# Moving the last 16 of 48 modulation pieces from the first stage into the expert sort of layer 0

## The chip, the cores and the metric

One core of a Trainium2 chip runs the whole program in one launch. The metric is the device time of one execution in microseconds (us). Five engines work side by side, each through its own list of instructions: TensorE (PE, with its weight loads PEld), VectorE (DVE), ScalarE (ACT), GpSimd (POOL) and SyncE (SP). They meet only at semaphores. SP issues nearly all transfers, in the order of its list; the transfers themselves run on the core's 16 DMA engines.

## What is computed

Two layers over 1024 latent tokens and 256 context tokens of width 1024. Layer 0 mixes with retention and a convolution, layer 1 with latent attention; each then has an expert-choice mixture of 16 experts. Shift, scale and gate of every sub-layer come from a modulation, a product of two vectors (of latent and of context) with a 1024 x 6144 matrix per layer:

```
silu_c, silu_cc = jax.nn.silu(c), jax.nn.silu(c_ctx)
for l in range(DEPTH):
    mod_x = (silu_c @ mod_w[l] + mod_b[l])[:, None, :]
    mod_c = silu_cc @ mod_w[l] + mod_b[l]
    sh1, sc1, g1, sh2, sc2, g2 = jnp.split(mod_x, 6, axis=-1)
    hx = ada_modulate(x, norm1_g[l], sh1, sc1)
    ...
    x = x + g1 * ox
    hx = ada_modulate(x, norm2_g[l], sh2, sc2)
    x = x + g2 * ec_moe(hx, router_w[l], moe_w_gate[l], moe_w_up[l], moe_w_down[l])

def ec_moe(h, router_w, w_gate, w_up, w_down):
    aff = jax.nn.softmax(jnp.einsum('bnd,de->bne', h, router_w), axis=-1)
    gates, idx = lax.top_k(aff.transpose(0, 2, 1), cap)      # 128 tokens of 1024 per expert
```

## The kernel before

**Modulation.** The two layers' matrices are laid out as six chunks of 2048 columns, three per layer, and a chunk as 8 pieces of 128 x 2048 (1 MB), one for each 128 rows of the contraction: 48 pieces. Chunk 3 holds layer 1's SH1 and SC1, chunk 4 its G1 and SH2, chunk 5 its SC2 and G2. PE multiplies a piece with four matmuls of 32 x 512 into one PSUM bank (`modulate`, L439), DVE adds the bias when a chunk is complete (`modulated`, L680), and SP stores the row to `mod_d` in HBM, from where the later stages read it.

**The stages** follow one another, and each is a block: it ends when every engine, SP too, has come to the end of its list, and the next begins behind a barrier. They are `front` (modulation, first norm, input projection), `retention`, `mixer_out` of layer 0 (output projection, second norm, routing, top-k), `experts` of layer 0, then attention, `mixer_out` and `experts` of layer 1.

**`front`** runs 70 steps, 7 column chunks of the input projection times 10 token tiles. A step is 24 matmuls of 128 x 512 on PE (`products`, L473, two halves of 12). In steps 10 to 49 PE multiplies one modulation piece behind the second half (`f.MODS = 40`). In steps 1 to 40 it then transposes the tile of the step before (`turn`, L173). ACT takes each step's sum out of PSUM (`evacuate`, L571, L573, L575); from step 20 on these writes to `fr_work` mark the steps, and the first by L575 belongs to step 50. ACT casts the weights of the next half chunk to a high part (L545, `high_w`) and DVE subtracts to get the low part (L664, `low_w`); for the second half of a chunk the buffer comes free with the first half of the last step of the chunk before. DVE also rotates tiles (L700 to L705) and does the 124 taps of the convolution (L715, L719), two per step up to step 40 and four per step after it. SP loads projection and modulation pieces into the same two buffers, `fr_raw`.

**`mixer_out`** of layer 0 keeps the output weights in two SBUF tiles, `w_high` and `w_low`. After the last tile DVE finds the 128 best tokens per expert in 16 rounds of max, index and replace (`Routing.sort`, L1670 to L1675). PE turns the tables (`Routing.turn`, L1711, L1714), DVE makes the index tables (L1686 to L1703), and POOL issues the gather of the first expert's tokens (`Routing.tokens`, L1721, L1726). Meanwhile SP has stored the last `h_d` tile (L1237) and issued the first expert's weights, 12 halves of 1 MB (`Routing.weights`, L1619). SP's list ends with a wait for a small load, `mo_off`.

**`experts`** starts with ACT casting halves 0 to 3 (L1934) and PE turning idle matrices (L181), then the gathered tokens.

Of the kernel before, what the change touches and what calls it, by code (L numbers as in the profile page):

```python
# [22 lines left out]
F32 = mybir.dt.float32  # L23
# [6 lines left out]
P = 128  # L30
# [95 lines left out]
def settle(eng, g):  # L126


    eng.sem_inc(g.tick, 1)
# [81 lines left out]
class Front:  # L211


    STEPS = EVC * NT
    MODS = 40

    def __init__(self):
        order = [(2 * c + b, "w", 10 * (c - 1) + (8 if c == 1 and b == 0 else 3 if b == 0 else 9))
# [34 lines left out]
def front(nc, io, g, conv):  # L253
    with ExitStack() as st:
# [66 lines left out]
        with nc.Block() as block:  # L321
            @block.sync
            def _(sp):
                def load_x(t):
                    if t >= 2:
                        sp.wait_ge(scaled, t)
                    sp.dma_start(x[t % 2], rows(io["tok"], t)).then_inc(x_in[t % 2], 16)

                def load_bias(n):
                    for s in range(2):  # L330
                        sp.dma_start(bias[s:P:32, :], io["mod_b"][4 * n:4 * n + 4, :]).then_inc(bias_in, 16)

                def store_mod(n):
                    sp.wait_ge(row_set, n + 1)
                    for s in range(2):
                        dst = io["mod_d"][s, n * 4 * BANK:(n + 1) * 4 * BANK].rearrange("(q n) -> q n", q=4)
                        sp.dma_start(dst, row[s:P:32, :]).then_inc(mod_out, 16)

                def load_raw(i):
                    n, kind, _ = f.pieces[i]  # L340
                    if i >= 2:
                        last, last_kind, _ = f.pieces[i - 2]
                        if last_kind == "w":
                            sp.wait_ge(lo_set, last + 1)
                        else:
                            sp.wait_ge(mod_read, last + 1)
                    if kind == "w":
                        src = rows(io["ev_w_in"], n // 2)[:, n % 2 * 4 * BANK:(n % 2 + 1) * 4 * BANK]
                    else:
                        src = rows(io["mod_w"], KD + n)  # L350
                    sp.dma_start(raw[i % 2][:, :], src).then_inc(raw_in[i % 2], 16)

                def load_cs(s):
                    last = before(ROPED, s)
                    if last is not None:
                        sp.wait_ge(rope, ropes(last))
                    sp.dma_start(cs[s % 2], rows(io["rope_ret"], s % NT)).then_inc(cs_in[s % 2], 16)

                def store(src, part, s, done):
                    for r in record(s % NT):  # L360
                        sp.dma_start(rows(io["rec_d"], r)[:, part * HALF:(part + 1) * HALF], src).then_inc(done, 16)

                sp.dma_start(cc[:, :], io["cc"]).then_inc(c_in, 16)
                sp.dma_start(gain_row, io["norm1_g"][0:1, :]).then_inc(gain_in, 16)
                sp.dma_start(g.ident[:, :], io["ident_d"]).then_inc(g.ident_in, 16)
                for k in range(KD):
                    sp.dma_start(g0[k], rows(io["mod_w"], k)).then_inc(g0_in[k], 16)
                sp.wait_ge(c_zero, 2)
                load_bias(0)
                load_x(0)  # L370
                load_raw(0)
                load_x(1)
                load_raw(1)
                store_mod(0)
                load_x(2)
                sp.wait_ge(mod_out, 32)
                load_bias(1)
                sp.dma_start(arow[1], mod_row(io["mod_d"], 1, 0, SC1)).then_inc(rows_in, 16)
                sp.dma_start(brow[1], mod_row(io["mod_d"], 1, 0, SH1)).then_inc(rows_in, 16)
                sp.dma_start(taps[:, :], io["conv_w"]).then_inc(small_in, 16)  # L380
                sp.dma_start(tapb[:, :], io["conv_b"]).then_inc(small_in, 16)
                for s in range(f.STEPS + 3):
                    if s < 2:
                        load_raw(s + 2)
                    if s + 3 < NT:
                        load_x(s + 3)
                    for i in f.loads(s):
                        if i >= 4:
                            load_raw(i)
                    if s - 1 in RAW_STORES:  # L390
                        c = chunk(s - 1)
                        sp.wait_ge(evac, s - 2 * NT)
                        store(qk[(s - 1) % 2], {3: R_K, 4: R_V, 5: R_GF, 6: R_GB}[c], s - 1, qk_out[(s - 1) % 2])
                    if s - 2 in RP_STORES:
                        sp.wait_ge(rope, ropes(s - 2))
                        store(rp[s % 2], R_K, s - 2, rp_out[s % 2])
                    if s - 2 in QK:
                        sp.wait_ge(turn_copied, s - 1)
                        store(turned_to[s % 2], R_QT if chunk(s - 2) == 2 else R_KT, s - 2, turned_out[s % 2])
                    if s + 1 in ROPED:  # L400
                        load_cs(s + 1)
                    if s >= 2 * NT - 2 and s % 8 == 2 and s <= f.MODS + NT:
                        n = (s - NT) // 8
                        store_mod(n)
                        if n < 5:
                            load_bias(n + 1)
                for b in range(2):
                    sp.wait_ge(qk_out[b], stored(RAW_STORES, f.STEPS - 2 + b))
                    sp.wait_ge(rp_out[b], stored(RP_STORES, f.STEPS - 2 + b))
                    sp.wait_ge(turned_out[b], stored(QK, f.STEPS - 2 + b))  # L410
                sp.wait_ge(mod_out, 32 * 6)

            @block.gpsimd
            def _(pool):
# [717 lines left out]
def mixer_out(nc, io, g, layer):  # L1132
# [8 lines left out]
    with ExitStack() as st:  # L1141
# [8 lines left out]
        y = carve(D)  # L1150
        aT = carve(D)
        ret = [carve(HALF) for b in range(2)]
        w_high, w_low = tile("w_high", [P, WOUT], F32R), tile("w_low", [P, WOUT], F32R)
        mix_high, mix_low = ([tile(f"{n}{b}", [P, D], F32R) for b in range(2)] for n in ("mix_high", "mix_low"))
        ssq, ms, nmax, esum, rsm, ssq_end = (tile(n, [P, 1]) for n in ("ssq", "ms", "nmax", "esum", "rsm", "ssq_end"))
        rstd = [tile(f"rstd{b}", [P, 1]) for b in range(2)]
        ex, aff, logit = tile("ex", [P, NE]), tile("aff", [P, NE]), tile("logit", [P, NE])
# [23 lines left out]

        affT_clear = sem("affT_clear")
        ro = Routing(nc, io, g, layer, tile, sem)
        END = nt - 1

        def ends(a):
# [11 lines left out]
        with nc.Block(no_gpsimd_drain=True) as block:  # L1198
            @block.sync
            def _(sp):  # L1200
# [46 lines left out]
                            load_x(At(0, b))  # L1247
                sp.dma_start(sq, io["norm2_g"][layer].partition_broadcast(P)).then_inc(gain_in, 16)
                ro.offsets(sp)
                run(sp, step, nt // 2, 0, XT // 2 - 1)  # L1250
                for b in range(2):
                    sp.wait_ge(x_out[b], 16 * (nt // 2 + 1))
                    settle(sp, g)
                    sp.wait_ge(h_out[b], 16 * (nt // 2 + 1))
                    settle(sp, g)
                sp.wait_ge(affT_set, nt)
                ro.weights(sp)
                sp.wait_ge(ro.off_in, 16)

            @block.tensor  # L1260
            def _(pe):
# [105 lines left out]
                turn_idle(nc, g, 6, 24)  # L1367
                for t in range(nt):
                    step(At(t // 2, t % 2))
                ro.turn(pe)  # L1370

            @block.vector
# [109 lines left out]
            def _(pool):  # L1482
                def step(a):
# [13 lines left out]
                    settle(pool, g)  # L1497
                    nc.gpsimd.tensor_tensor(rstd[a.b][:, :], ms[:, :], g.mhalf[:, 0:1], ALU.pow).then_inc(root, 1)
                nc.gpsimd.memset(g.affT[:, :], -1.0).then_inc(affT_clear, 1)
                run(pool, step, nt // 2, 1, nt // 2 - 1)  # L1500
                for b in range(2):
                    pool.wait_ge(h_out[b], 16 * (nt // 2 + 1))
                    settle(pool, g)
                ro.tokens(pool)

            @block.scalar
            def _(act):
# [100 lines left out]
                for t in range(nt):  # L1608
                    step(At(t // 2, t % 2))
                act.wait_ge(affT_set, nt)  # L1610
        sem.release()


# [9 lines left out]
def load_later(sp, io, g, part):  # L1623

    w = KD * (QL + KVL + ROPE)
    if part == 0:
        for j in range(4):
            c = slice(j * w // 4, (j + 1) * w // 4)
            sp.dma_start(g.ring[:, c], io["od_w_in"][:, c]).then_inc(g.later_in[j], 16)
        sp.dma_start(g.ring[:, w:w + D], io["norm1_g"][1].partition_broadcast(P)).then_inc(g.later_rows_in, 16)  # L1630
    else:
        for m, which in enumerate((SC1, SH1)):
            for s in range(2):
                a = g.later_rows + (2 * s + m) * D
                sp.dma_start(g.ring[:, a:a + D], mod_row(io["mod_d"], s, 1, which)).then_inc(g.later_rows_in, 16)


class Routing:
# [448 lines left out]
class Heads:  # L2087
# [39 lines left out]
    def tile(self, slot):  # L2127

        n = slot - KEYT
        return n if 0 <= n < self.BATCHES * KEYT else None  # L2130
# [895 lines left out]
```

## Time and profile before

| | |
|---|---|
| median of 3 runs | 3079.29 us (3076.08 to 3084.25) |
| the profiled execution: its time / span of its trace | 3077.75 us / 3075.9 us |
| mean granted TensorE clock | 0.966 of full speed |
| PE / DVE / ACT / POOL busy | 92% / 69% / 51% / 24% of the span |
| `front` | from 0 to about 501 us |
| sort and what follows it in `mixer_out` of layer 0 | 802 to 845 us |

A row of the timeline gives start, duration, engine, line, operation, what it writes and reads and how many instructions were merged; in brackets how long the engine had been idle before and what released it. SPq rows are DMA issues: their duration is that of the issue, not of the transfer. The time from issue to landing is given apart.

### The profile page before, as it was taken

The numbers are of one execution on the slowest core, as the hardware profiler recorded it, in microseconds if no ns is written. First come the engines' busy times: TensorE is split into PE (matmuls) and PEld (weight loads), VectorE is DVE, ScalarE is ACT, GpSimd is POOL, SyncE is SP. The second block draws the span as 40 slices with busy tenths as digits, with TensorE's granted clock in tenths as the row PEclk, the third lists the DMA queues.
The fourth block names the chain that finished last, engine by engine and source line by source line (L and its number), as shares of the span: only waits on it lengthen the run. The fifth ranks groups of instructions, "written<-read, shape, count | busy, mean of one in ns | idle before, by whom it ended". The sixth has DMA issues, their size and how long they took to land. (4 is left out here: it accounts for less than half of the span.)

```text
span 3075.9 us, 47738 instructions
## 1 busy us (share of the span) xinstructions
PE 2839.5 (92%) x16908; PEld 2284.8 (74%) x16908; DVE 2124.6 (69%) x2559; ACT 1563.6 (51%) x2208; POOL 731.9 (24%) x1245
## 2 busy tenths in 40 slices
PE   7999997779499999999987989999998949999998
PEld 4766686768377777777767878888887838888887
DVE  4576753844677776776755457777765489999997
ACT  3212113532165555555544456677674237777775
POOL 1000001820011121221205765656620001111111
PEclk9999998989799999999998999999999969999999
DMA  6367724444567887887862000000012479999995
GB/s 242 130 212 246 250 98 191 145 146 154 221 229 292 292 297 291 301 299 298 303 213 81 18 10 25 17 20 16 8 67 103 144 307 383 396 392 393 397 398 186
DMA packets 129838, 631.43 MB, mean 205 GB/s; under 512 B 14913, under 2 KB 29377, under 8 KB 70946
## 3 DMA queue, kind: packets, MB, share of 16 engines
q1 hardware_dynamic: 117410, 591.86, 50.8%
q0 software_dynamic: 12288, 37.75, 4.9%
q8 instruction: 81, 1.33, 0.2%
q14 instruction: 59, 0.48, 0.0%
HBM read 563.40 MB, written 66.16 MB: 205 GB/s over the span
## 5 line engine op out<-in xcount | busy, mean ns | idle before, releaser
L2005 DVE TENSOR_TENSOR ex_wlo<-ring,ex_whi 128x2048 fp32r<-128x2048 f32 x384 | 877.4, 2290 | 216.3 <-ACT ex_whi L1934 211.9
L1934 ACT CAST ex_whi<-ring 128x2048 fp32r<-128x2048 f32 x384 | 727.6, 1904 | 295.3 <-PE psum L1899 208.9
L1899 PE MATMUL psum<-ex_whi,ex_xh 128*128 128x512 f32 x1024 | 404.5, 395 | 4.4 <-DVE ex_xl L2019 4.4
L1899 PE MATMUL psum<-ex_whi,ex_xl 128*128 128x512 f32 x1024 | 400.0, 391 | 0.0
L1899 PE MATMUL psum<-ex_wlo,ex_xh 128*128 128x512 f32 x1024 | 399.3, 390 | 0.0
L1899 PEld LDWEIGHTS psum<-ex_whi,ex_xh 128*128 128x128 f32 x1024 | 192.5, 188 | 49.9 <-issue 11.4
L473 PE MATMUL psum<-fr_whi,fr_hh 128*128 128x512 f32 x560 | 223.6, 401 | 3.9 <-DVE fr_hl L658 2.5
L1899 PEld LDWEIGHTS psum<-ex_whi,ex_xl 128*128 128x128 f32 x1024 | 192.7, 188 | 41.0
L1899 PEld LDWEIGHTS psum<-ex_wlo,ex_xh 128*128 128x128 f32 x1024 | 192.8, 188 | 38.8
L473 PE MATMUL psum<-fr_wlo,fr_hh 128*128 128x512 f32 x560 | 217.9, 391 | 0.7 <-DVE fr_wlo L664 0.7
L473 PE MATMUL psum<-fr_whi,fr_hl 128*128 128x512 f32 x560 | 217.9, 391 | 0.0
L1899 PE MATMUL psum<-ex_whi,ex_hh 128*128 128x512 f32 x512 | 209.4, 409 | 0.0
L1899 PE MATMUL psum<-ex_whi,ex_hl 128*128 128x512 f32 x512 | 200.7, 392 | 0.0
L1899 PE MATMUL psum<-ex_wlo,ex_hh 128*128 128x512 f32 x512 | 200.0, 391 | 0.0
L719 DVE SCALAR_TENSOR_TENSOR conv_y<-conv_u,fr_taps,conv_y 128x1295 f32<-128x1295 f32 x120 | 180.0, 1560 | 0.0
L1802 POOL DMA_INDIRECT x_d<-ex_yc,idx_s x16 | 25.7, 1604 | 606.0 <-DVE ex_yc L2047 606.0
L1802 POOL DMA_INDIRECT out_x<-ring,idx_x x16 | 52.3, 3271 | 479.9 <-DVE ring L2040 479.9
L2392 PE MATMUL psum<-la_kh,la_qh 128*128 128x512 f32 (+1 forms) x384 | 146.9, 386 | 0.1
L2695 DVE TENSOR_TENSOR la_pTl<-psum,la_pTh 128x512 fp32r<-128x512 f32 x160 | 110.1, 688 | 48.5 <-ACT la_pTh L2544 44.1
L2392 PE MATMUL psum<-la_kl,la_qh 128*128 128x512 f32 (+1 forms) x384 | 137.1, 357 | 0.0
L473 PEld LDWEIGHTS psum<-fr_whi,fr_hh 128*128 128x128 f32 x560 | 105.4, 189 | 31.8 <-ACT fr_work L573 5.9
L2670 DVE COPY la_taken<-psum 128x448 f32<-128x448 f32 (+2 forms) x146 | 94.5, 647 | 46.3 <-PE psum L2382 27.8
(316 smaller groups left out, 6050.8 us busy)
## 6 DMA issues: line engine op xcount, KB each, us to landing
ring<-in_moe_w SPq DMA_DIRECT2D x384, 1024.0 KB, 8.5
fr_raw<-in_mod_w SPq DMA_DIRECT2D x40, 1024.0 KB, 5.5
rec_d<-fr_work SPq DMA_DIRECT2D x72, 256.0 KB, 5.9
fr_raw<-in_ev_w_in SPq DMA_DIRECT2D x14, 1024.0 KB, 5.8
ring<-rec_d SPq DMA_DIRECT2D x10, 1024.0 KB, 15.4
h_d<-ring SPq DMA_DIRECT2D x18, 512.0 KB, 3.0
fr_arena<-in_mod_w SPq DMA_DIRECT2D x8, 1024.0 KB, 11.8
ring<-mod_d SPq DMA_DIRECT2D x15, 512.0 KB, 7.5
```

The lines of the kernel that those rows point to most:

```text
L473: last = nc.tensor.matmul(g.psum[:, bank(s), :], pairs[n][0][t][:, 4 * b + k, :], pairs[n][1][m % 3][:, k, :], start=(b == 0 and i == 0), ...
L719: nc.vector.scalar_tensor_tensor(conv.y[:, j, :], us, w, conv.y[:, j, :], ALU.mult, ALU.add).then_inc(conv_set[j], 1)
L1802: pool.indirect_dma_start(dst, bass.IndirectOffsetOnAxis(ap=idx[:, e:e + 1], axis=0), src[:, :], None, compute_op=ALU.add).then_inc(done, 16)
L1899: last = nc.tensor.matmul(g.psum[:, 2 + i % 2, :], x[:, 4 * b + k, :], w[n][:, k, :], start=(b == 0 and k == 0 and first == 0), stop=(b == ...
L1934: nc.scalar.copy(whi[m % RING][:, :, :], slot(i)[:, 4 * b:4 * b + 4, :]).then_inc(hi_set, 1)
L2005: nc.vector.tensor_tensor(wlo[n][:, :, :], slot(i)[:, 4 * b:4 * b + 4, :], whi[n][:, :, :].bitcast(F32), ALU.subtract).then_inc(lo_set, 1)
L2392: last = nc.tensor.matmul(score_bank(n, c), q, k[s][:, m, k0:k1], start=(i == 0), stop=(i == len(products) - 1))
L2670: nc.vector.tensor_copy(taken[:, s % 3, c], g.psum[:, bank(s), c]).then_inc(out_set, 1)
L2695: nc.vector.tensor_tensor(pTl[tile % 2][:, :], g.psum[:, turn_bank(tile), :], pTh[tile % 2][:, :].bitcast(F32), ALU.subtract).then_inc(pl_ ...
```

## The change

`f.MODS` falls from 40 to 24: the pieces of chunks 4 and 5 leave steps 34 to 49 of `front`, and with them their loads, two bias loads, two `modulated` and two stores. A new class `Rest` does these 16 pieces in `mixer_out` of layer 0. SP loads `cc` and the biases near the start of the stage. When the last output product is done, it loads ten pieces into the place of `w_high` and `w_low`, then six more, each as PE has read the piece that was in the slot, then the first expert's weights, and last it stores the two rows and waits until they have landed. PE multiplies the 16 pieces before it turns the sort's tables. ACT makes the SiLU and copies two banks out, POOL adds the biases. Cut to its core:

```diff
@@ class Front
-    MODS = 40
+    MODS = 24
@@ mixer_out: SP
                 ro.offsets(sp)
+                if even:
+                    rest.vectors(sp)
                 run(sp, step, nt // 2, 0, XT // 2 - 1)
+                if even:
+                    sp.wait_ge(summed, nt + 2)
+                    for j in range(rest.SLOTS):
+                        rest.load(sp, j)
                 for b in range(2):
                     sp.wait_ge(x_out[b], 16 * (nt // 2 + 1))
                     settle(sp, g)
                     sp.wait_ge(h_out[b], 16 * (nt // 2 + 1))
                     settle(sp, g)
                 sp.wait_ge(affT_set, nt)
+                if even:
+                    for j in range(rest.SLOTS, rest.PIECES):
+                        rest.load(sp, j)
                 ro.weights(sp)
+                if even:
+                    rest.store(sp)
                 sp.wait_ge(ro.off_in, 16)
@@ mixer_out: PE
                 for t in range(nt):
                     step(At(t // 2, t % 2))
+                if even:
+                    pe.wait_ge(y_set, END + 1)
+                    rest.products(pe)
                 ro.turn(pe)
@@ mixer_out: POOL
                 nc.gpsimd.memset(g.affT[:, :], -1.0).then_inc(affT_clear, 1)
+                if even:
+                    rest.clear(pool)
                 run(pool, step, nt // 2, 1, nt // 2 - 1)
                 for b in range(2):
                     pool.wait_ge(h_out[b], 16 * (nt // 2 + 1))
                     settle(pool, g)
+                if even:
+                    rest.add(pool)
                 ro.tokens(pool)
@@ mixer_out: ACT
                 act.wait_ge(affT_set, nt)
+                if even:
+                    rest.silu(act)
+                    rest.take(act)
@@ new
+class Rest:
+    SLOTS = 10
+    FIRST = 1 + Front.MODS // KD
+    CHUNKS = 6 - FIRST
+    PIECES = CHUNKS * KD
+    def load(self, sp, j):
+        if j >= self.SLOTS:
+            sp.wait_ge(self.read, j - self.SLOTS + 1)
+        sp.dma_start(self.w[j % self.SLOTS][:, :], rows(self.io["mod_w"], KD * self.FIRST + j)
+                     ).then_inc(self.w_in[j % self.SLOTS], 16)
+    def store(self, sp):
+        for n in range(self.CHUNKS):
+            sp.wait_ge(self.summed, n + 1)
+            a = (self.FIRST + n) * 4 * BANK
+            for s in range(2):
+                dst = self.io["mod_d"][s, a:a + 4 * BANK].rearrange("(q n) -> q n", q=4)
+                sp.dma_start(dst, self.row[n][s:P:32, :]).then_inc(self.stored, 16)
+        sp.wait_ge(self.stored, 32 * self.CHUNKS)
+    def add(self, pool):
+        for n in range(self.CHUNKS):
+            pool.wait_ge(self.taken, n + 1)
+            pool.wait_ge(self.bias_in, 32 * self.CHUNKS)
+            self.nc.gpsimd.tensor_tensor(self.row[n], self.row[n], self.bias[n], ALU.add).then_inc(self.summed, 1)
+    def take(self, act):
+        for n in range(self.CHUNKS):
+            act.wait_ge(self.read, KD * (n + 1))
+            self.nc.scalar.copy(self.row[n], self.g.psum[:, 2 + n, :]).then_inc(self.taken, 1)
+    def products(self, pe):
+        pe.wait_ge(self.c_set, 1)
+        for j in range(self.PIECES):
+            n, k = divmod(j, KD)
+            pe.wait_ge(self.w_in[j % self.SLOTS], 16 * (j // self.SLOTS + 1))
+            for q in range(4):
+                last = self.nc.tensor.matmul(...)
+            last.then_inc(self.read, 1)
```

In `front`, PE's list loses one row in each of 16 steps. This is the first of them, in step 34, between the products of that step and the transposes of the tile before (the code line is `modulate`'s):

```order
 L473 MATMUL psum<-fr_wlo,fr_hh_53 128x512
 L473 MATMUL psum<-fr_whi,fr_hl_63 128x512
-L439 MATMUL psum<-fr_raw,fr_sc 32x512 x4
 L173 MATMUL psum<-ident,fr_work 128x128 x4
 L473 MATMUL psum<-fr_whi,fr_hh_54 128x512
```

Nothing takes its place: the next step's products follow directly on the transposes, and from step 41 on, on the products of the step before.

At the end of `mixer_out`, SP's list before holds the last stores of `x_d` and `h_d`, the expert's weights and then the end of the block and the first loads of `experts`:

```order
L1237 DMA h_d<-ring 128x1024
L1234 DMA x_d<-ring 128x1024
L1237 DMA h_d<-ring 128x1024
L1619 DMA ring<-in_moe_w 128x2048 x12
L1198 UNCONDITIONAL_BRANCH
L1768 UNCONDITIONAL_BRANCH
L1770 DMA ring<-mod_d 128x1024
L1775 DMA ex_growc<-mod_d 32x256 x4
```

The same place in the changed kernel, from the tenth piece on (`rest_w_5628` is the last slot, `rest_w_5619` the first one used again; L1643 are the expert's weights, L1704 the stores of the two rows, two transfers for each chunk):

```order
L1695 DMA rest_w_5628<-in_mod_w 128x2048
L1695 DMA rest_w_5619<-in_mod_w 128x2048
L1695 DMA rest_w_5620<-in_mod_w 128x2048
L1695 DMA rest_w_5621<-in_mod_w 128x2048
L1695 DMA rest_w_5622<-in_mod_w 128x2048
L1695 DMA rest_w_5623<-in_mod_w 128x2048
L1695 DMA rest_w_5624<-in_mod_w 128x2048
L1643 DMA ring<-in_moe_w 128x2048 x12
L1704 DMA mod_d<-ring 4x512 x4
L1201 UNCONDITIONAL_BRANCH
L1870 UNCONDITIONAL_BRANCH
L1872 DMA ring<-mod_d 128x1024
```

Sixteen 1 MB loads now stand ahead of the 12 MB of weights, and four small stores, which SP waits for, behind them, before the block's end.

PE's list at the same place, before (the last router product and transpose of `mixer_out`, the sort's tables, and the idle turns of `experts`):

```order
L1301 MATMUL psum<-router,ring 128x16 x4
L1323 MATMUL psum<-ident,mo_aff 16x128
L1711 MATMUL psum<-ident,mo_rank 128x48 x2
L1714 MATMUL psum<-ident,mo_four 128x16 x2
L1198 UNCONDITIONAL_BRANCH
L1827 UNCONDITIONAL_BRANCH
L181 MATMUL psum<-ident 128x128 x20
```

And of the changed kernel, from the fourteenth of the 16 pieces on:

```order
L1734 MATMUL psum<-rest_w_5622,ring 32x512 x4
L1734 MATMUL psum<-rest_w_5623,ring 32x512 x4
L1734 MATMUL psum<-rest_w_5624,ring 32x512 x4
L1813 MATMUL psum<-ident,mo_rank 128x48 x2
L1816 MATMUL psum<-ident,mo_four 128x16 x2
L1201 UNCONDITIONAL_BRANCH
L1929 UNCONDITIONAL_BRANCH
L181 MATMUL psum<-ident 128x128 x20
```

The turn of the sort's tables now stands behind the products of all 16 pieces.

## Rows read from the trace of the kernel before

**Rows 1.** The page: the span, and each engine's busy time (share) and instructions.
```profile
span 3075.9 us, 47738 instructions
PE 2839.5 (92%) x16908; PEld 2284.8 (74%) x16908; DVE 2124.6 (69%) x2559; ACT 1563.6 (51%) x2208; POOL 731.9 (24%) x1245
```
**Rows 2.** Timeline of ACT: evacuations of steps 34, 35, 42, 48 to 50, 52, 53.
```profile
282.32 0.60 ACT L571 ACTIVATE fr_work<-psum 128x512 f32<-128x512 f32 x1 [4.90 <-PE psum L473]
289.39 0.60 ACT L571 ACTIVATE fr_work<-psum 128x512 f32<-128x512 f32 x1 [4.90 <-PE psum L473]
...
339.08 0.59 ACT L573 COPY fr_work<-psum 128x512 f32<-128x512 f32 x1 [6.08 <-PE psum L473]
...
379.80 0.59 ACT L573 COPY fr_work<-psum 128x512 f32<-128x512 f32 x1 [6.08 <-PE psum L473]
...
386.47 0.59 ACT L573 COPY fr_work<-psum 128x512 f32<-128x512 f32 x1 [0.76 <-PE psum L473]
...
393.51 0.60 ACT L575 ACTIVATE fr_work<-psum 128x512 f32<-128x512 f32 x1 [4.23 <-PE psum L473]
...
404.39 0.60 ACT L575 ACTIVATE fr_work<-psum 128x512 f32<-128x512 f32 x1 [4.84 <-PE psum L473]
...
409.83 0.60 ACT L575 ACTIVATE fr_work<-psum 128x512 f32<-128x512 f32 x1 [3.04 <-PE psum L473]
```
**Rows 3.** Timeline of PE: the turns in steps 8, 9 and 10.
```profile
102.20 0.38 PE L173 MATMUL psum<-ident,conv_y 128*128 128x128 f32 x2
...
107.93 0.38 PE L173 MATMUL psum<-ident,conv_y 128*128 128x128 f32 x2
...
114.74 0.44 PE L173 MATMUL psum<-ident,conv_y 128*128 128x128 f32 x2
```
**Rows 4.** Timeline of DVE: 24 taps, then the low part for step 50.
```profile
343.71 35.56 DVE L719 SCALAR_TENSOR_TENSOR conv_y<-conv_u,fr_taps,conv_y 128x1295 f32<-128x1295 f32 x24
385.75 2.29 DVE L664 TENSOR_TENSOR fr_wlo<-fr_raw,fr_whi 128x2048 fp32r<-128x2048 f32 x1 [6.48 <-ACT fr_whi L545]
```
**Rows 5.** End of `mixer_out` and start of `experts`, timeline of all engines.
```profile
802.16 0.33 SPq L1237 DMA_DIRECT2D h_d<-ring  x1
...
804.93 8.02 SPq L1619 DMA_DIRECT2D ring<-in_moe_w  x12
...
839.30 0.45 PE L1711 MATMUL psum<-ident,mo_rank 48*128 48x48 f32 x2 [38.08 <-DVE mo_four L1682]
...
843.77 0.89 POOL L1726 DMA_INDIRECT xc<-h_d,idx_c  x1 [0.30 <-issue]
845.47 0.33 SPq L1770 DMA_DIRECT2D ring<-mod_d  x1
```
**Rows 6.** Windows: length, busy of PE, PEld, DVE, ACT, POOL, PE's clock, DMA share, GB/s.
```profile
810.00:815.00 5.00, 0.00 (x0) 0.00 (x0) 4.76 (x12) 0.00 (x0) 0.00 (x0) 0.50 1.01 424
```
**Rows 7.** The expert weights' issues from 800 us: times to landing, and the twelfth issue.
```profile
DMA to landing us min/median/max: 5.1/13.9/26.6
...
L1619 SPq DMA_DIRECT2D ring<-in_moe_w x1: 2048/2048/2048, 810.9 to 810.9; - x1
```
**Rows 8.** A load of 0.5 KB behind nine of 512 KB: its issue and landing.
```profile
L1654 SPq DMA_DIRECT2D mo_off<-in_ctx_off x1: 492/492/492, 642.3 to 642.3; - x1
DMA to landing us min/median/max: 11.9/11.9/11.9
```
**Rows 9.** The end of `retention`: POOL's last sum, SP's last store, the next stage's first load; that store's landing.
```profile
629.02 1.26 POOL L1035 TENSOR_TENSOR conv_u<-conv_u,ring 128x512 f32<-128x512 f32 x1
630.30 0.33 SPq L864 DMA_DIRECT2D mix_d<-conv_u  x1
...
633.48 0.35 SPq L1202 DMA_DIRECT2D mo_gn<-in_ret_gn_g  x1
...
DMA to landing us min/median/max: 2.0/2.0/2.0
```
**Rows 10.** PE's modulation matmuls of the first chunk: ns each, min/median/max.
```profile
L439 PE MATMUL psum<-fr_arena,fr_sc x64: 592/1061/1062, 7.0 to 25.0; 128*32 128x512 f32 x64
```

More of the change, by code:

```diff
@@ L404, in _ @@
                         store_mod(n)
-                        if n < 5:
+                        if n < f.MODS // KD:
                             load_bias(n + 1)
@@ L410, in _ @@
                     sp.wait_ge(turned_out[b], stored(QK, f.STEPS - 2 + b))
-                sp.wait_ge(mod_out, 32 * 6)
+                sp.wait_ge(mod_out, 32 * (1 + f.MODS // KD))
             @block.gpsimd
@@ L1152, in mixer_out @@
         ret = [carve(HALF) for b in range(2)]
+        w_at = nc.sbuf_base
         w_high, w_low = tile("w_high", [P, WOUT], F32R), tile("w_low", [P, WOUT], F32R)
         mix_high, mix_low = ([tile(f"{n}{b}", [P, D], F32R) for b in range(2)] for n in ("mix_high", "mix_low"))
+        assert nc.sbuf_base == w_at + 16 * BANK * Rest.SLOTS
         ssq, ms, nmax, esum, rsm, ssq_end = (tile(n, [P, 1]) for n in ("ssq", "ms", "nmax", "esum", "rsm", "ssq_end"))
@@ L1183, in mixer_out @@
         ro = Routing(nc, io, g, layer, tile, sem)
+        rest = Rest(nc, io, g, w_at, sem) if even else None
         END = nt - 1
@@ L1635, in load_later, with __init__, vectors, clear @@
                 sp.dma_start(g.ring[:, a:a + D], mod_row(io["mod_d"], s, 1, which)).then_inc(g.later_rows_in, 16)
+class Rest:
[3 more added lines that the diff above has]
+    PIECES = CHUNKS * KD
+    def __init__(self, nc, io, g, at, sem):
+        self.nc, self.io, self.g = nc, io, g
+        carve = Carve(g.ring, PIECES * PIECE + D)
+        self.cc, sc = carve(KD * 2), carve(KD * 32)
+        self.sc = sc.rearrange("p (k n) -> p k n", k=KD)
+        self.bias, self.row = ([carve(BANK) for n in range(self.CHUNKS)] for m in range(2))
+        self.w = [nc.alloc_sbuf_tensor_at(f"rest_w{j}", [P, 4 * BANK], F32, offset=at + 16 * BANK * j)
+                  for j in range(self.SLOTS)]
+        self.w_in = [sem(f"rest_w_in{j}") for j in range(self.SLOTS)]
+        self.c_in, self.bias_in, self.zeroed, self.c_set = (
+            sem("rest_" + n) for n in ("c_in", "bias_in", "zeroed", "c_set"))
+        self.read, self.taken, self.summed, self.stored = (
+            sem("rest_" + n) for n in ("read", "taken", "summed", "stored"))
+    def vectors(self, sp):
+        sp.dma_start(self.cc, self.io["cc"]).then_inc(self.c_in, 16)
+        sp.wait_ge(self.zeroed, 1 + self.CHUNKS)
+        for n in range(self.CHUNKS):
+            for s in range(2):
+                b = 4 * (self.FIRST + n)
+                sp.dma_start(self.bias[n][s:P:32, :], self.io["mod_b"][b:b + 4, :]).then_inc(self.bias_in, 16)
+    def load(self, sp, j):
[7 more added lines that the diff above has]
+            a = (self.FIRST + n) * 4 * BANK
+            for s in range(2):
+                dst = self.io["mod_d"][s, a:a + 4 * BANK].rearrange("(q n) -> q n", q=4)
+                sp.dma_start(dst, self.row[n][s:P:32, :]).then_inc(self.stored, 16)
+        sp.wait_ge(self.stored, 32 * self.CHUNKS)
+    def clear(self, pool):
+        self.nc.gpsimd.memset(self.sc, 0.0).then_inc(self.zeroed, 1)
+        for n in range(self.CHUNKS):
+            self.nc.gpsimd.memset(self.bias[n], 0.0).then_inc(self.zeroed, 1)
+    def add(self, pool):
+        for n in range(self.CHUNKS):
+            pool.wait_ge(self.taken, n + 1)
+            pool.wait_ge(self.bias_in, 32 * self.CHUNKS)
+            self.nc.gpsimd.tensor_tensor(self.row[n], self.row[n], self.bias[n], ALU.add).then_inc(self.summed, 1)
+    def silu(self, act):
+        act.wait_ge(self.c_in, 16)
+        act.wait_ge(self.zeroed, 1)
+        self.nc.scalar.activation(self.sc[:, :, 0:2], self.cc.rearrange("p (k s) -> p k s", s=2), ACT.Silu).then_inc(self.c_set, 1)
+    def take(self, act):
+        for n in range(self.CHUNKS):
+            act.wait_ge(self.read, KD * (n + 1))
[6 more added lines that the diff above has]
+            for q in range(4):
+                last = self.nc.tensor.matmul(self.g.psum[32 * q:32 * q + 32, 2 + n, :], self.sc[:, k, :],
+                                             self.w[j % self.SLOTS][:, q * BANK:(q + 1) * BANK],
+                                             start=(k == 0), stop=(k == KD - 1))
+            last.then_inc(self.read, 1)
```

## The prediction

> **What bounds the kernel now.** I read the page first: PE is busy for 92% of the 3075.9 us and no other engine comes near [rows 1]. So a matmul taken off PE's list inside a stage that PE fills shortens the program, and one put where PE stands idle costs nothing by itself. The change is such a trade. The question is what else comes with it at the new place.
>
> For the old place I read ACT's timeline of `front`. The evacuations mark PE's steps, since each follows its step's last product. With a modulation piece and a turn a step takes 289.39 - 282.32 = 7.07 us, with a piece alone 386.47 - 379.80 = 6.67, with neither 409.83 - 404.39 = 5.44 [rows 2]. The last is 24 matmuls back to back, so PE bounds these steps.
>
> For the new place I read the timeline of all engines behind the last tile of `mixer_out`. PE has nothing for 38.08 us until the sort's tables come at 839.30, and `experts` makes its first load at 845.47 [rows 5]. The DMA engines are not idle there. SP issues 12 MB of expert weights from 804.93 on, and the windows show 424 GB/s at a DMA share of 1.01, which is full [rows 5, 6]. The first of the twelve lands 5.1 us after its issue, at 810.0; the twelfth is issued at 810.9 and takes 26.6, so it lands at 837.5 [rows 5, 7]. That is 27.5 / 11 = 2.50 us a megabyte, one behind the other. The weights are in 8 us before `experts` starts. This is all the slack the queue has there, and the change puts 16 MB more ahead of them: 40 us.
>
> **The change, part by part.**
>
> *The removal in `front`.* All 16 steps from 34 to 49 lose a piece. Before, from the evacuation of step 34 to that of step 50 they take 393.51 - 282.32 = 111.19 us [rows 2]. Steps 41 to 49 have no turn and fall to 5.44 us: 9 x 5.44 = 49.0. Steps 34 to 40 keep the turn. For them I take what a piece costs beside a turn from steps 8 to 10: 107.93 - 102.20 = 5.73 without a piece, 114.74 - 107.93 = 6.81 with one, so 1.08 [rows 3]; 7 x (7.07 - 1.08) = 41.9. Together 90.9, a gain of 20.3 us. That also takes off the short waits of PE for a piece that is not there yet.
>
> DVE gives some of it back. After step 42 it runs 24 taps without a pause, 343.71 to 379.27, and only then the low part that step 50 needs, at 385.75 after 6.48 us of waiting [rows 4]. That wait is for the buffer, which comes free with the first half of step 49, 2.72 us before its evacuation, at 383.75. From the start of the taps that is 40.0 us. In it lie the gains of seven pieces (steps 42 to 48, counted from the evacuation of step 42 at 339.08, on which the start of the taps hangs): 339.08 to 379.80 is 40.7 us for six steps and becomes 6 x 5.44 = 32.6, and the piece of step 48 goes too, 1.2. So the buffer comes free 40.0 - 8.1 - 1.2 = 30.7 us after the start of the taps, and PE wants the low part 5.44 us later, at 36.1. DVE has it at 35.56 + 2.29 = 37.9. PE stalls for 1.8 us, once, since four taps a step are then no longer queued ahead of anything urgent. The gain in `front` is 20.3 - 1.8 = **18.5 us**. Bounds: 16 x 1.08 less the stall is 15.5; with no stall 20.3, and 20.8 with a little on turn steps.
>
> Two `modulated` on DVE, six small transfers and 16 MB of loads go as well. I count them at nothing: the row stores and biases are hidden under products, and the DMA engines are not what PE waits for.
>
> *Early in `mixer_out`*: one more small load and four of 8 KB on SP, three memsets on POOL. They lie beside PE's wait for the norm's gain, issued before them. Behind them on SP stands only the load of tile 2, wanted some 15 us later. Nothing.
>
> *The loads in the sort.* SP reaches them when the last `h_d` store is issued, at 802.16 [rows 5], so the first is issued at about 802.5. At +5.1 it would land at 807.6; behind the 0.5 MB of `h_d` up to 1.2 later. I take 808.0. Ten are issued at once. The eleventh waits for the first to be read, and so on, but they go out 20 us ahead of their turn in the stream, so the stream does not break. At 2.50 us each, piece 16 lands at 808.0 + 15 x 2.5 = 845.5, and the twelfth half of the weights at 808.0 + 27 x 2.5 = **875.5**.
>
> *PE's products there.* A piece cost 1.1 to 1.2 us in `front`; the matmul rows of the first chunk show 592 ns at one level of the clock and 1061 at the other [rows 10], so at worst 2.2 us a piece, still less than 2.5. PE is done with the last at 847.7 at the latest. The sort's tables, ready at 839.3, are turned only then, 8.4 us late. What followed them took 843.77 + 0.89 - 839.30 = 5.4 us to POOL's last gather [rows 5]: 853.0.
>
> *The store behind the weights.* This is what I think decides. ACT's copy (0.6) and POOL's sum (1.26 for such a tile [rows 9]) make the second row ready at about 850. SP has by then queued all 12 weights, so the store of this row goes into the queue behind them, and SP must see it landed before the block ends. Does a small transfer wait for large ones ahead of it? A load of 0.5 KB issued behind nine of 512 KB took 11.9 us [rows 8]; a 256 KB store in a quiet queue took 2.0 [rows 9]. So it waits. It lands not before the last weights, at 875.5 plus between nothing and the 2.0 of a quiet queue; I take 0.6. From such a landing to the next stage's first load `retention` took 633.48 - 632.3 = 1.2 [rows 9]. `experts` starts at 877.3 instead of 845.47: **+31.8 us**. Bounds: 30.0 (first landing 807.6, 2.47 us a megabyte from 424 GB/s, no lag) to 34.1 (808.9, 2.50, lag 2.0).
>
> *After it.* All weights and the tokens are in when `experts` starts, as before, and its opening is casts on ACT, as before. Nothing comes back.
>
> On the queue the Trainium skill has two statements. "DMA: Bandwidth & Descriptors", section "Queues, rings and completion order", says that each DMA engine consumes a ring's descriptors in ring order, though a later one may finish its write first; by that the store waits as in the sum, with a lag at the low end. The same page, section "Anatomy of one DMA", gives a fixed cost of about 2 us for a transfer whose size is small; taken alone that would have the store landed at about 853, and the kernel faster, which is the first rival. The trace agrees with the first (11.9 us for 0.5 KB [rows 8]) and with the second only where the queue is empty (2.0 us [rows 9]).
>
> *Sum*: -18.5 + 31.8 = +13.3 us. Against the profiled execution's own 3077.75 that is 3091.1; the median of the runs is 1.5 above that execution, so 3092.6. I say 3092. From the bounds: 30.0 - 20.8 = +9.2 to 34.1 - 15.5 = +18.6, that is 3088.5 to 3098.
>
> **The rivals.**
>
> *The store slips past the weights* (the other side). If the four engines or the queue serve an 8 KB store in some 2 us, SP is done at about 853 and the block ends with POOL's gather at 853.0. `experts` then starts 8.4 us late, and its weights arrive from 848.0 on at 2.5 us a half, each faster than PE uses one (12 matmuls, 2.72). Then 8.4 - 18.5 = -10.1: 3069. For it: the store is tiny and the DMA work of 12 halves is spread over all engines. Against it: the 11.9 us [rows 8]. It decides if the store lands before about 871. Chance 0.10.
>
> *DVE becomes the bound of `front`.* If its rotations wait for stores and it falls behind in steps 34 to 40 as well, turns come late. Its work there is a rotation and two taps, about 5.1 us a step against 5.99, so I do not expect it. If half the gain went, -9: 3101. Chance 0.05.
>
> *The loads hold each other up.* If the slots of pieces 11 to 16 come free late, or the queue takes no more than some ten transfers (the twelfth issue took 2.05 us [rows 7]), SP is held at its issues. The stream itself stays full as long as about ten are in flight. Only a gap in it costs, 2.5 us for each megabyte; 3 to 8 us: 3097 to 3101. Chance 0.06.
>
> *Something shortens the wait* (weights faster than 424 GB/s, a smaller stall): 3080 to 3088. Chance 0.05.
>
> **How the numbers follow.** The forecast's own case has 0.74 and 3088.5 to 3098. Within 0.3% (9.2 us, about what a measurement of this kernel can tell from no change) means 3070 to 3088.5. The case of the slipping store lies at the edge, 3069, mostly in faster. So faster 0.09, same 0.13 (the rest of that case, the shortened wait and the lower end of the forecast), slower 0.78. For 8 in 10 the range goes from 3085 to 3100.
>
> **What would show it.** In the changed trace: evacuations 5.44 us apart from step 41 to 49 and about 6.0 from 34 to 40, and one stall of 1.8 us of PE on the low part at step 50; `retention` starting about 18.5 us sooner. In the sort, 28 landings 2.5 us apart, the tables turned about 8.4 us late, and then all engines idle for some 24 us until SP's last wait, a DMA of `mod_d`, ends; DMA share near 1.0 until then. I am wrong if the stores land within a few us, or if the front gains much less than 1.1 us a step.

## The result, and the profile after

The change makes the kernel slower by 0.47%: ratio to before 1.0047, 95% interval 1.0038 to 1.0056, with medians of 3092.36 us (3087.49 to 3095.77, 11 runs) after and 3076.73 us (3071.29 to 3086.93, 11 runs) before. The forecast was 3092, slower.

The page after, as [rows 1]:

```profile
span 3091.6 us, 47746 instructions
PE 2850.8 (92%) x16908; PEld 2288.6 (74%) x16908; DVE 2124.0 (69%) x2557; ACT 1564.2 (51%) x2211; POOL 736.7 (24%) x1250
```

PE's instructions are the same in number. The busy shares tell nothing of what happened; the stages do.

**The first stage.** ACT's timeline, the evacuations of steps 34, 35, 42, 48, 49 and 50, as [rows 2]:

```profile
287.42 0.60 ACT L571 ACTIVATE fr_work<-psum 128x512 f32<-128x512 f32 x1 [4.92 <-PE psum L473]
293.36 0.60 ACT L571 ACTIVATE fr_work<-psum 128x512 f32<-128x512 f32 x1 [4.86 <-PE psum L473]
...
334.31 0.59 ACT L573 COPY fr_work<-psum 128x512 f32<-128x512 f32 x1 [4.85 <-PE psum L473]
...
366.95 0.59 ACT L573 COPY fr_work<-psum 128x512 f32<-128x512 f32 x1 [4.85 <-PE psum L473]
372.39 0.59 ACT L573 COPY fr_work<-psum 128x512 f32<-128x512 f32 x1 [0.75 <-PE psum L473]
...
379.84 0.60 ACT L575 ACTIVATE fr_work<-psum 128x512 f32<-128x512 f32 x1 [5.56 <-PE psum L473]
```

Steps with a turn are 5.90 to 5.94 us apart and those without 5.44; from step 34 to 50 they take 379.84 - 287.42 = 92.42 us in place of 111.19. The last gap is 7.45. DVE's timeline and PE's wait list say why, as [rows 4]:

```profile
338.94 35.57 DVE L719 SCALAR_TENSOR_TENSOR conv_y<-conv_u,fr_taps,conv_y 128x1295 f32<-128x1295 f32 x24
374.42 2.29 DVE L664 TENSOR_TENSOR fr_wlo<-fr_raw,fr_whi 128x2048 fp32r<-128x2048 f32 x1
```
```profile
PE psum L473 <- DVE fr_wlo L664: 1.7, 1, 1.7
```

The 24 taps now run straight into the low part, with no idle time in brackets where before stood 6.48 us, and PE waits 1.7 us for it.

**The sort.** The timelines of SP, PE and POOL, as [rows 5]. L1695 are the pieces, L1643 the expert's weights, L1704 the stores of the two rows, L1872 the first load of `experts`:

```profile
787.17 0.33 SPq L1240 DMA_DIRECT2D h_d<-ring  x1
787.56 20.49 SPq L1695 DMA_DIRECT2D rest_w<-in_mod_w  x16
808.17 27.98 SPq L1643 DMA_DIRECT2D ring<-in_moe_w  x12
836.20 5.30 SPq L1704 DMA_DIRECT2D mod_d<-ring  x4
864.45 0.33 SPq L1872 DMA_DIRECT2D ring<-mod_d  x1
```
```profile
793.17 1.93 PE L1734 MATMUL psum<-rest_w,ring 128*32 128x512 f32 x8 [6.94 <-DMA rest_w<-in_mod_w]
...
831.21 1.93 PE L1734 MATMUL psum<-rest_w,ring 128*32 128x512 f32 x8 [0.50 <-DMA rest_w<-in_mod_w]
833.08 0.45 PE L1813 MATMUL psum<-ident,mo_rank 48*128 48x48 f32 x2
```
```profile
833.88 1.26 POOL L1716 TENSOR_TENSOR ring<-ring 128x512 f32<-128x512 f32 x1 [19.40 <-ACT ring L1726]
836.85 1.21 POOL L1823 DMA_INDIRECT ring<-h_d,idx_x  x1 [1.72 <-DVE idx_s L1805]
838.36 0.89 POOL L1828 DMA_INDIRECT xc<-h_d,idx_c  x1 [0.30 <-issue]
```

PE reads the first piece at 793.17, 5.6 us after its issue, and the last at 831.21: 38.04 / 15 = 2.54 us a piece. This is the pace at which they land, since PE waits ahead of each. POOL has issued the last gather at 839.25. Then nothing happens on any compute engine until 864.45. The longest waits of SP name the reason, and a window from inside this gap shows it (columns as in [rows 6]):

```profile
SPq L1201 <- DMA mod_d<-ring: 21.5, 1, 21.5
SPq L1695 <- PE psum L1734: 10.8, 5, 2.5
```
```profile
850.00:855.00 5.00, 0.00 (x0) 0.00 (x0) 0.00 (x0) 0.00 (x0) 0.00 (x0) 0.50 1.01 421
861.00:863.00 2.00, 0.00 (x0) 0.00 (x0) 0.00 (x0) 0.00 (x0) 0.00 (x0) 0.50 0.15 57
```

SP has issued the last store at 841.5 and waits 21.5 us, until 863.0, for four transfers of 8 KB. Until about 861 the DMA engines run full at some 421 GB/s, with the weights that stand ahead of the stores. The issue and the landing of the twelfth and last of these weights:

```profile
L1643 SPq DMA_DIRECT2D ring<-in_moe_w x1: 2075/2075/2075, 834.1 to 834.1; - x1
DMA to landing us min/median/max: 29.0/29.0/29.0
```

It lands at 834.1 + 29.0 = 863.1, which is the moment when SP's wait ends. From the last `h_d` store to the first load of `experts` it is 864.45 - 787.17 = 77.3 us; before it was 845.47 - 802.16 = 43.3.

The two terms as measured in one execution each: -18.8 and +34.0. Around them single executions differ by some us of their own, as the last section shows.

### The profile page after: what moved, and what is told of

Read it like the earlier page. It is cut to its first block and busy times, and to the rows that moved or that the text cites. A ratio compares the mean times of both kernels' runs of the same rounds, so it can differ in the third digit from the quotient of the medians.

```text
span 3091.6 us, 47746 instructions
## 1 busy us (share of the span) xinstructions
PE 2850.8 (92%) x16908; PEld 2288.6 (74%) x16908; DVE 2124.0 (69%) x2557; ACT 1564.2 (51%) x2211; POOL 736.7 (24%) x1250
```

## The experiments

Every ratio is to runs of the kernel before on the same chip; those had medians of 3075.2 to 3075.9 us. The experiments ran on three chips, so two of them are compared by their ratios, not by their times.

**One load of 16.** In `Rest.load` only the first piece is loaded, and PE multiplies it 16 times (the result is not the reference's):

```diff
     def load(self, sp, j):
-        if j >= self.SLOTS:
-            sp.wait_ge(self.read, j - self.SLOTS + 1)
+        if j:
+            return
...
-            pe.wait_ge(self.w_in[j % self.SLOTS], 16 * (j // self.SLOTS + 1))
+            if j == 0:
+                pe.wait_ge(self.w_in[0], 16)
```

> The changed kernel, but of the 16 pieces in the sort only the first is loaded, and PE multiplies it 16 times; the modulation rows of layer 1's chunks 4 and 5 are so not the reference's. All waits, copies, sums and stores stay. It takes 15 MB out of the queue ahead of the weights. My theory (the queue): the weights are landed by about 8 us before the block can end, the stores follow them at once, and experts starts as early after the last h_d store as before the change, 43 us (changed kernel: 77). Time: before less the gain of the first stage, 3076.7 - 18.8 = about 3058, ratio to before 0.994. Rival (PE's products in the sort, or the waits and barriers of the new class, are what costs): most of the 34 us stays, 3085 to 3092.

Measured: 3055.99 us (3052.97 to 3063.52, 5 runs), ratio 0.9939 (0.9925 to 0.9953). SP's timeline, the last `h_d` store and the first load of `experts`:

```profile
789.86 0.33 SPq L1240 DMA_DIRECT2D h_d<-ring  x1
...
833.29 0.33 SPq L1873 DMA_DIRECT2D ring<-mod_d  x1
```

That is 43.4 us, as before the change. All products, copies, sums, waits and stores are there and cost nothing; 15 MB in the queue cost the whole 34 us. The rival falls. (Here PE is done with its products before the sort's tables come, since it waits for one piece only. The wait for the other 15 is part of what the queue costs.)

**Both places.** `f.MODS = 40` and `FIRST = 4`: the first stage as before, the sort as in the change.

```diff
-    MODS = 24
+    MODS = 40
...
-    FIRST = 1 + Front.MODS // KD
+    FIRST = 4
```

> The kernel before with the new class added: the 16 pieces are multiplied in the first stage as before and once more in the sort (the second result overwrites the first with the same values). It measures the sort's part by itself. If the two parts add up, as my sum assumes: 3076.7 + 34 = about 3111, ratio 1.011, with 77 us from the last h_d store to the start of experts. Rival: the first stage gains less than its steps show, because later stages give some back or take some; then this run is nearer to the changed kernel, below 3106, and the gain of the first stage (this minus the changed kernel) is well under 18 us.

Measured: 3109.43 us (3108.01 to 3112.26, 4 runs), ratio 1.0113 (1.0097 to 1.0128). From `h_d` to `experts`:

```profile
802.82 0.33 SPq L1240 DMA_DIRECT2D h_d<-ring  x1
...
880.07 0.33 SPq L1872 DMA_DIRECT2D ring<-mod_d  x1
```

77.25 us. The sort's part alone costs 1.13%, or 34.8 us; less the change's own 0.47% (14.5 us) the first stage gives 20.3, somewhat more than the 18.8 of one trace, within the intervals (about +-5 us). The parts add up.

**The stores on ACT's queue.** One call moves from SP's list to the end of ACT's:

```diff
                 ro.weights(sp)
-                if even:
-                    rest.store(sp)
...
                     rest.take(act)
+                    rest.store(nc.scalar)
```

> The changed kernel with the stores of the two rows issued, and waited for, by ACT on its own DMA queue in place of SP, behind whose ring the 12 MB of weights stand. My theory (a small transfer waits for what stands ahead in its own ring): the stores land some 2 to 5 us after their issue, and experts starts about 53 us after the last h_d store instead of 77. Not all of the 24 us comes back: the first loads of experts (the gate row, 5 transfers) are now issued by SP behind weights still on the way, they land only when those have, and DVE wants them 14 us after the start of experts; that should give back some 9 us. Time 3092 - 24 + 9 = about 3077, ratio to before 1.000. Rival (all queues share the engines' backlog: the stores wait for the bytes, not for the ring): they land with the last weights, and the time stays at 3092.

Measured: 3077.2 us (3074.36 to 3081.58, 11 runs), ratio 1.0005 (0.9995 to 1.0015). Timelines of SP, ACT's queue and POOL, then the landing of `experts`' small loads (32 KB each) and what DVE waited for:

```profile
783.89 0.33 SPq L1240 DMA_DIRECT2D h_d<-ring  x1
...
830.39 2.95 ACTq L1703 DMA_DIRECT2D mod_d<-ring  x4
...
835.54 0.89 POOL L1827 DMA_INDIRECT xc<-h_d,idx_c  x1 [0.30 <-issue]
839.23 0.33 SPq L1871 DMA_DIRECT2D ring<-mod_d  x1
```
```profile
L1876 SPq DMA_DIRECT2D ex_growc<-mod_d x4: 423/628/1642, 839.6 to 842.2; - x4
...
  DVE ex_wlo L2106: 11.9, 1
...
DMA to landing us min/median/max: 22.1/22.7/23.0
```

The last two of the twelve weights, and a window from the stores' landing:

```profile
L1642 SPq DMA_DIRECT2D ring<-in_moe_w x2: 2047/2060/2074, 829.1 to 831.2; - x2
DMA to landing us min/median/max: 30.8/31.1/31.5
```
```profile
835.00:840.00 5.00, 0.72 (x4) 0.75 (x5) 0.00 (x0) 0.75 (x1) 1.13 (x2) 0.50 1.01 423
```

The trace has no landing for these stores, but it bounds it. The last is issued at about 833, and `experts` starts at 839.23, behind ACT's wait for them: they land in some 5 us. The weights are still moving at a DMA share of 1.01, and the last of them, issued at 831.2, lands only at about 862.7. So a small transfer does not wait for the bytes on their way but for what stands ahead in its own queue. The Trainium skill has this in "DMA: Bandwidth & Descriptors", section "Queues, rings and completion order": each engine takes a ring's descriptors in order and goes round between the rings that have work. The second half of the expectation came as well. The queue delay moved on to the next small loads on SP's queue: they took 22 to 23 us, and DVE stood 11.9 us for them. `experts` starts 55.3 us after the `h_d` store, so 22 us came back at the block's end. The ratios differ by 0.42%, or 12.9 us, so some 9 were lost again, as expected.

**The stores first.** The same stores on SP, ahead of all the weights, the wait left at the end:

```diff
+                if even:
+                    rest.store(sp)
                 ro.weights(sp)
                 if even:
-                    rest.store(sp)
+                    sp.wait_ge(rest.stored, 32 * rest.CHUNKS)
```

> The changed kernel with the four stores issued ahead of all 12 halves of the weights, so that SP holds the weights back until the second row is summed. The block can then end early, but nothing is done about the loads of experts behind the weights. My theory: experts starts some 60 us after the last h_d store (changed kernel 77, before 43), and then DVE waits some 10 us for the gate rows, which SP issued behind weights that land until 71 + 13 us after that store: 3092 - 17 + 10 = about 3085, ratio to before 1.0025. Rival (only the end of the block counts): 3092 - 17 = 3075.

Measured: 3085.68 us (3081.13 to 3089.06, 10 runs), ratio 1.0029 (1.0019 to 1.0039).

```profile
787.39 0.33 SPq L1240 DMA_DIRECT2D h_d<-ring  x1
...
846.54 1.23 SPq L1873 DMA_DIRECT2D ring<-mod_d  x1
```
```profile
DVE ex_wlo L2108 <- DMA ex_growc<-mod_d: 16.2, 1, 16.2
```

59.2 us to `experts`, as expected, that is 18 us sooner than in the changed kernel. What sets the start now is SP's own list, which issues the twelve weights from 835.9 to 845.1. The wait for the gate rows is 16.2 us where 10 were expected. By the ratios (0.18%, or 5.5 us) the kernel gained 12 to 13 us less than the 18, so most of this wait counts but not all of it. The time is the expected one.

**Four halves.** Four of the first expert's halves ahead of the stores, the other eight in `experts`, behind the gate rows' loads:

```diff
     def weights(self, sp):
-        for m in range(HALVES):
+        for m in range(4 if self.ctx else HALVES):
             load_half(sp, self.io, self.g, self.layer * NE, m)
@@ experts: SP, behind the loads of grow and growc
+                if ctx:
+                    for m in range(4, HALVES):
+                        load_half(sp, io, g, 0, m)
```

> The changed kernel with only the first 4 of the 12 halves of the first expert's weights issued ahead of the stores; the other 8 are issued in experts behind the gate rows' loads. Same bytes, other order. My theory: the stores land with the fourth half, 10 us after the last piece, so experts starts 20 us sooner than in the changed kernel, about 57 us after the last h_d store, and nothing waits later, since halves come every 2.5 us and PE uses one in 2.7. Time 3092 - 20 = about 3072, ratio to before 0.9985. Rival (the weights themselves are late, whoever waits): experts starts sooner but PE waits for halves 4 to 11 by as much, and the time stays near 3092.

Measured: 3068.23 us (3063.24 to 3075.05, 11 runs), ratio 0.9982 (0.9973 to 0.9991): faster than before.

```profile
782.24 0.33 SPq L1240 DMA_DIRECT2D h_d<-ring  x1
...
810.96 20.35 SPq L1704 DMA_DIRECT2D mod_d<-ring  x4
837.98 0.33 SPq L1872 DMA_DIRECT2D ring<-mod_d  x1
```

The 20.35 us of the stores' row are mostly SP's wait for the second row. The start comes 55.7 us after the `h_d` store, and DVE and PE wait for no transfer at the start of `experts`. The bytes are those of the changed kernel, so its loss against this run (0.65%, or some 20 us; 21.6 at the block's end) is one of order alone.

**One chunk.** `f.MODS = 32`, in the change's order (the first loop of loads ends at `min(rest.SLOTS, rest.PIECES)`):

```diff
-    MODS = 24
+    MODS = 32
```

> Half of the change: only the last chunk (8 pieces) goes to the sort, in the changed kernel's order (weights, then the store). Both terms by the same reasoning: the first stage loses the pieces of steps 42 to 49, nine gaps that fall to 5.44 us, and keeps the one stall of DVE: -9.1 us. The queue carries 20 MB ahead of the store in place of 28: experts starts 14 us later than before the change in place of 34. Sum +5: about 3080.5, ratio to before 1.0016. Rival (a fixed cost of the new class makes up most of the 34 us): 3088 or more.

Measured: 3081.24 us (3077.15 to 3085.8, 11 runs), ratio 1.0015 (1.0006 to 1.0024).

```profile
795.20 0.33 SPq L1240 DMA_DIRECT2D h_d<-ring  x1
...
853.10 0.34 SPq L1872 DMA_DIRECT2D ring<-mod_d  x1
```

57.9 us: +14.6 for 8 MB less, so the two runs differ by 19.4 us for 8 MB, 2.4 us a megabyte. Steps 42 to 50 take 45.5 us in place of 54.4.

**One chunk, store first, weights split.** The edits of the runs with the stores first and with four halves, on top of it.

> One chunk in the sort, its store ahead of the weights, 4 of the 12 halves in mixer_out and the other 8 in experts behind the gate rows' loads. 8 pieces (20 us), the sum and 4 halves (10 us) fit into the sort's 38 us: experts starts 43 us after the last h_d store, as before the change, and nothing in it waits. All that is left is the first stage's gain of 9.1: 3066.5, ratio to before 0.9970. Rival: the later issue of 8 halves leaves experts waiting, 3070 or more.

Measured: 3065.47 us (3061.99 to 3069.35, 6 runs), ratio 0.9964 (0.9951 to 0.9977).

```profile
791.77 0.33 SPq L1240 DMA_DIRECT2D h_d<-ring  x1
...
835.20 0.33 SPq L1873 DMA_DIRECT2D ring<-mod_d  x1
```

43.4 us: the sort carries the chunk for nothing, and the first stage's gain is kept whole.

**Three taps.** On the kernel with four halves:

```diff
-                        for n in range(3 if s < 2 * NT else 2 if s <= 4 * NT else 4):
+                        for n in range(3 if s < 2 * NT else 2 if s <= 4 * NT else 3 if s < 5 * NT else 4):
```

> As the run with four halves ahead of the stores, and DVE does 3 taps of the convolution per step in steps 41 to 49 in place of 4. If the 1.7 us for which PE waits at step 50 come from the 24 taps queued ahead of the low part, they go and nothing takes their place: ratio to that run 0.9994, to before 0.9976, the wait of PE for the low part gone from the trace. Rival: the taps end later and something at the end of the stage waits, no gain.

Measured: 3066.58 us (3063.47 to 3069.68, 6 runs), ratio 0.9967 (0.9954 to 0.9981). The evacuations of steps 42 and 50, first without, then with the edit:

```profile
328.02 0.59 ACT L573 COPY fr_work<-psum 128x512 f32<-128x512 f32 x1 [4.85 <-PE psum L473]
...
373.57 0.60 ACT L575 ACTIVATE fr_work<-psum 128x512 f32<-128x512 f32 x1 [5.58 <-PE psum L473]
```
```profile
330.64 0.59 ACT L573 COPY fr_work<-psum 128x512 f32<-128x512 f32 x1 [4.85 <-PE psum L473]
...
374.16 0.60 ACT L575 ACTIVATE fr_work<-psum 128x512 f32<-128x512 f32 x1 [3.55 <-PE psum L473]
```

45.55 against 43.52 us: the stall is gone, 2.0 us, and PE's list of waits names the low part no more. The cause of the stall is so shown. In the whole time the step is too small to be seen: the intervals of the two ratios overlap.

**One chunk with three taps.** Both together.

> One chunk in the sort with its store first and the weights split, and 3 taps per step in steps 41 to 49. Only step 42 on loses its piece here, so the same 24 taps stand ahead of the low part and the same 1.7 us should go: 3064 against 3065.5 for the run without the taps, ratio to before 0.9959. Rival: in noise, no gain.

Measured: 3067.52 us (3063.89 to 3071.12, 11 runs), ratio 0.9973 (0.9964 to 0.9982). Again 2.0 us less in steps 34 to 50 (99.93 against 101.97), and no gain in the time against the run without it; that run had 6 values and this one 11, and their intervals overlap. Whether it is the faster one stays open. The fastest kernels here that load every piece, 0.3 to 0.4% below before, are the two with one chunk and split weights and the one with two chunks, four halves and three taps; these runs do not tell them apart.

## Why the prediction was right

**The gain in `front`**: forecast 90.9 us for steps 34 to 50 and a stall of 1.8, that is 92.7; measured 92.42 with a stall of 1.7. The steps with a turn came out at 5.90 to 5.94, not 5.99. The cause of the stall was right too (three taps remove it). The pieces, their loads and two `modulated` had no other effect there, as said: the five traces with both chunks in the sort alone (after, one load, stores on ACT's queue, stores first, four halves) have 92.35 to 92.8 us for steps 34 to 50.

**The queue in the sort**: a first landing 5.8 us after the `h_d` store was forecast; PE reads the first piece 6.0 us after it. Forecast 2.50 us a megabyte; from the first landing to that of the last weight it is (863.1 - 793.1) / 27 = 2.59, made up of 2.54 for the pieces and (863.1 - 831.1) / 12 = 2.67 for the weights. That is the one part that was too small, by 2.5 us. The lag of the store behind the weights, forecast at 0.6, was nothing, and from the end of SP's wait to `experts` it was 1.45 us, not 1.2. Together `experts` started 77.3 us after the `h_d` store, not 75.1, so the term was +34.0 and not +31.8, at the upper bound given. One thing in the stream the sum had left out. The first expert's gathers, 0.66 MB on GpSimd's queue, ran before in a queue that the weights had left, and now beside them: they landed 8.7 and 8.8 us after their issue, at 845.5 and 847.2, and the weights next to them came 3.5 and 3.6 us apart. At 421 GB/s they are worth 1.6 us, by estimate; no run takes them out.

**PE's products there**: forecast done by 8.4 us after the tables are ready. The tables were ready at 824.3 and turned at 833.08, 8.8 us late, and it did not matter, since SP's wait lasted far longer. With four halves it nearly matters: POOL's last gather is issued at 834.4, and SP's wait for the stores, behind the fourth half, ends at 836.5. So `experts` starts 12.4 us late instead of 34, and some 2 us of it are still the stores'.

**The store behind the weights** was called what decides, and it is: with the same bytes and another order the kernel is 0.65% faster than the change. The rival that the store slips past the weights did not happen on SP's own queue. On ACT's queue it does. That run was not the rival's -10 for two reasons. `experts` starts 12.0 us late there, not 8.4, which gives -18.8 + 12.0 = -6.8. And there is a thing which neither the sum nor the rival had: the gate rows' loads of `experts` are the next small transfers behind the weights on SP's queue, and DVE waits for them. Whether they too would have slipped past in the rival as written, and so whether its 3069 was right, no run shows. The fixed cost of about 2 us, which the prediction takes from the Trainium skill ("DMA: Bandwidth & Descriptors", section "Anatomy of one DMA"), is stated there for transfers issued by GpSimd. These stores are SP's, and the wait for them was 21.5 us.

**The sum** -18.5 + 31.8 = +13.3 was measured as -18.8 + 34.0 = +15.2 in the traces and as +14.5 in the ratio. That 3092 was hit to 0.4 us is luck: the base it was added to (3079.3, the median of three runs) was 2.6 us above the median of eleven, and the sum was short by about as much. The rival that DVE bounds more of the first stage fell: the gaps of steps 34 to 40 are even. That of the loads holding each other up did not happen either: SP's issues were held (20.49 us for 16, 27.98 for 12), but the DMA share stayed at 0.98 to 1.02 in every window of 5 us from 790 to 835.

## What to carry to other kernels

An idle stretch of one engine is not idle on the queue: before work is moved into it, count the bytes that already go through it and what is late behind them. Here the new loads (40 us) went into a queue with 8 us of slack. A small store that a stage's end waits for belongs ahead of bulk loads which nobody needs yet, or on another engine's queue; after that, look for the next small transfer that stands behind the same bulk. Ask too whether the stage has to wait for the store at all. The two rows are read first by layer 1, at 1608 us in the changed kernel's trace (L1659), and a kernel that waits for the stores only there was not tried. Half of such a change can have a better sum than the whole. With its store first and eight weights moved, one chunk costs the sort nothing and two cost 12.4 us; in the change's order one chunk costs 14.6 and two 34.

## What the runs showed beside

One load in `front`, the last modulation piece ahead of step 34, comes late in some executions: from step 33 to 34 it is 7.5 us in six of the eleven traces, before's among them, and 9.9 to 11.7 in the other five, one of which is of the kernel with both places, whose first stage is that of before. In the changed kernel's trace it was 11.1. So a single execution carries some 4 us that belong to no edit, which is most of why its shift at the last `h_d` store was 15.0 us and not 18.8. In the five late ones PE waits 2.1 to 2.9 us for this load; why it is late stays open.

PE worked through the pieces of the sort mostly at half clock: 1.93 us a piece with waits of 0.5 between, at a granted clock of 0.50 in 6 of the 9 windows of 5 us from 790 to 835, where the same eight instructions took 1.06 in `front` at full clock. It did not matter, because the pieces came every 2.54 us.
